# Gram products and decay matrices of the head two ahead, moved under the scan

## The chip, the cores and the metric

One core of a Trainium2 chip runs the whole program. The metric is device time in microseconds (us), the median of several executions. The program is one diffusion-transformer layer over 1024 sample tokens and 256 prompt tokens (1280 in all, ten blocks of 128). The change touches only its DeltaNet stage, the function `phase_heads`, which in the kernel before runs from about 166 to 1420 us of the profiled execution.

## The reference, cut to what matters

For each of 8 heads, q, k and v come from a projection, a five-tap convolution over tokens and a SiLU. For each direction (forward, backward) the tokens are cut into chunks and

```
diff  = cum[i] - cum[j]                       # cumulated log decays
tmat  = I + beta_i * (k_i . k_j) * exp(diff)  # strictly lower part
wk,uv = solve(tmat, [beta*gamma*k, beta*v])   # unit triangular
a_qk  = (q_i . k_j) * exp(diff)               # lower part with diagonal
scan over chunks:
  u = uv - wk @ s
  o = gamma * (q @ s) + a_qk @ u
  s = exp(g_end) * s + k_dec.T @ u
```

The two directions are added, normalised, and multiplied with SiLU(z). Forward and backward chains are independent, and so are sample and prompt tokens.

## The kernel before, in words

The kernel uses chunks of 128 tokens: 8 blocks of sample tokens and 2 of prompt tokens. Heads are a software pipeline. The loop is `for h in heads` with `h` from -2 to 7. In step `h` the kernel scans head `h`, prepares the rest of head `n = h+1`, and begins head `m = h+2`. Every engine has its own in-order queue with that same loop, and the queues meet only at semaphores.

**The scan of head h** (`scan` on TensorE, `under_scan` on ScalarE and VectorE) has 8 rounds. Round i works on sample block i forward and block 7-i backward; four prompt units are appended to rounds 1 to 4 by `scan_rounds`. A unit needs, in turn: a product of K with the state (L1084), VectorE's right-hand side (L1448), a product with the inverse (L1099), ScalarE's copy `u` (L1292), a product with the decayed keys (L1108) and VectorE's update of the state (L1459). Between these TensorE fills its time by `filler()`: 24 slices of the bf16 projections of the tiles Q and V of head h+1 and K of head h+2 (L1044), nine matmuls each (six at h=6, where only two tiles are left). Unit c uses PSUM bank c: 0 forward, 1 backward, 2 prompt. Into gaps of their queues, ScalarE puts the copies of the projections (L1241) and VectorE the convolution taps of Q and V (L1416 and L1419, five each), by a place number, two places per round: `tap(2*i)` after the right-hand sides, `tap(2*i+1)` after the state updates.

**After the scan** comes a chain for head n: VectorE transposes the inverse of the 32x32 diagonal blocks (L1499, L1500, which release `s.diag_out`), ScalarE spreads them (`y_diag`), TensorE multiplies up to 64 and 128 wide blocks in two levels, and so on up to the products QK. For head m, the step ends with the K taps, SiLU, squares, the sums SSK on TensorE (L1133), three groups of Gram products G0 to G2 (L1127, ten products of 128x128), their scaling into `mat` on VectorE (L1559, twenty operations), ScalarE's gathering of the diagonal blocks (L1404) and VectorE's transpose of them to `mat_in` (L1564). These intermediate results use PSUM banks 0 to 2 in rotation (`bank_uses`, `to_write`): a use waits until the use three places before it has been read, and the scan waits until the last three have been read.

**GpSimd** turns `mat_in` into the inverse of all diagonal blocks (`inverse(m)`, 31 steps of two operations, L992 and L995) while the next scan runs. Its queue also holds the bf16 low parts of the weight tiles (`low`, L171). Before, the one of V stands after step 2 of the inverse, the one of K after step 12, and the one of Z behind it; at h=5 there is no K tile left, and Z alone stands behind the inverse. Behind these come the decay matrices `at` of the next head (L962, L964).

Of the kernel before, what the change touches and what calls it, by code (L numbers as in the profile page):

```python
# [16 lines left out]
ALU = mybir.AluOpType  # L17
ACT = mybir.ActivationFunctionType
# [12 lines left out]
C = 128  # L31
# [724 lines left out]
def scan_rounds():  # L756

    r = [[(0, i, 0, True, i < NB_S - 1), (1, NB_S - 1 - i, 1, True, i < NB_S - 1)] for i in range(NB_S)]
    for i, (t, d, state_in) in enumerate(((8, 0, False), (9, 0, True), (9, 1, False), (8, 1, True))):
        r[1 + i].append((2, t, d, state_in, True))  # L760
    return r


# [10 lines left out]
def bank_uses():  # L774

    uses = []
    for h in range(-2, H):
        n, m = h + 1, h + 2
        now = []
        if 0 <= n < H:  # L780
            now += ["SSQ", "KT0", "KT1", "KT2", "L1V0", "L1V1", "L1E0", "L1E1", "VT0", "VT1", "VT2", "L2V00", "L2V01", "L2V10", "L2V11"]
        if h >= 0:
            now += ["OT0", "OT1", "OT2"]
        if 0 <= n < H:
            now += ["L2F00", "L2F01", "L2F10", "L2F11", "QK0", "QK1", "QK2"]
        if m < H:
            now += ["SSK", "G0", "G1", "G2"]
        uses += [(h, u) for u in now]
    return uses

# [12 lines left out]
def phase_heads(K, outer):  # L803
# [3 lines left out]
    with ExitStack() as st:  # L807
# [66 lines left out]
        s.mat_clamp = K.sem("h_mat_clamp")  # L874
        s.mat_exp = K.sem("h_mat_exp")
        s.mat = K.sem("h_mat")
        s.mat_d = K.sem("h_mat_d")
        s.min = K.sem("h_min")
        s.o_sq = K.sem("h_o_sq")
# [27 lines left out]
        with nc.Block() as block:  # L907
# [47 lines left out]
            def _(pool):  # L955
# [56 lines left out]
                for h in heads:  # L1012
                    n, m = h + 1, h + 2
                    if is_head(n):
                        decays_at(n)
                        scaled_q(n)
                    if is_head(n + 1):
                        low(("Q", n + 1))
                    if is_head(m):
                        decays_mat(m)  # L1020
                    late = [t for t in (("K", m + 1), ("Z", n + 1)) if is_head(t[1])]
                    if is_head(m):
                        inverse(m, {2: [t for t in (("V", n + 1),) if is_head(t[1])], 12: late[:1] if len(late) == 2 else []})
                        for t in late[-1:]:
                            low(t)
                    elif n + 1 == H:
                        low_pair(K, pool, q0 + 2 * H, "u")

            @block.tensor
            def _(pe):  # L1030
# [20 lines left out]
                def to_write(h, name):  # L1051
# [3 lines left out]
                        pe.wait_ge(s.read_act if read_by_act(last[1]) else s.read_dve, READ_NUMBER[last])  # L1055
                    return bank[:, i % 3, :]

                def scan(h):
                    tiles = tiles_under_scan(h)
                    total, gap = 72 * len(tiles), 0  # L1060
# [6 lines left out]

                    for last in [x for x in USES if x[0] < h][-3:]:
                        pe.wait_ge(s.read_act if read_by_act(last[1]) else s.read_dve, READ_NUMBER[last])
                    if h:  # L1070
                        pe.wait_ge(s.of, 3 * h)
                    for b in range(3):
# [3 lines left out]
                    for i, units in enumerate(ROUNDS):  # L1076
                        for un in units:
                            c, t, d, state_in, state_out = un
                            if not state_in:
                                continue  # L1080
                            if LATEST[un]:
                                pe.wait_ge(s.state, len(WRITES) * h + WRITES[LATEST[un][0]] + 1)
                            sv = state[:, d if c < 2 else 2 + d, :]
                            pe.matmul(bank[:, c, 0:C], blk(kt[:, h % 2], t), sv, start=True, stop=True).then_inc(s.ks, 1)  # L1084
                        for un in units:
                            c, t, d, state_in, state_out = un
                            if state_in:
                                pe.matmul(o_out(t), qg[:, d, t * C:(t + 1) * C], state[:, d if c < 2 else 2 + d, :], start=False, stop=False, skip_group_check=True)
                        filler()
                        if i == 0:  # L1090
                            pe.wait_ge(s.lev_dve, 9 * h + 9)
                            pe.wait_ge(s.lev_act, 9 * h + 9)
                            pe.wait_ge(s.vt, h + 1)
                        for un in units:
                            c, t, d, state_in, state_out = un
                            if state_in:
                                pe.wait_ge(s.rhs, len(READS) * h + READS[un] + 1)
                            rhs = r[:, c, :] if state_in else vt[:, d, t, :]
                            pe.matmul(bank[:, c, C:2 * C], y[:, d, t, :], rhs, start=True, stop=True).then_inc(s.yr, 1)  # L1099
                        filler()  # L1100
                        if i == 0:
                            pe.wait_ge(s.kd, h + 1)
                            pe.wait_ge(s.at, 3 * (h + 1))
                        for un in units:
                            c, t, d, state_in, state_out = un
                            pe.wait_ge(s.u, len(UNITS) * h + UNIT[un] + 1)
                            if state_out:
                                pe.matmul(bank[:, c, 2 * C:3 * C], kd[:, d, t, :], u[:, c, :], start=True, stop=True).then_inc(s.kdu, 1)  # L1108
                        for un in units:
                            c, t, d, state_in, state_out = un  # L1110
                            mm = pe.matmul(o_out(t), at[:, d, t, :], u[:, c, :], start=False, stop=True, skip_group_check=True)
                        if i == NB_S - 1:
                            mm.then_inc(s.scan_end, 1)
                        filler()
# [66 lines left out]
                for h in heads:  # L1181
# [39 lines left out]
                    if is_head(m):  # L1221
                        pe.wait_ge(s.sq_k, m + 1)
                        rw = raw[:, CONV["K", m] % 2]
                        sums(h, "SSK", lambda t: rw[:, 2 + off(t):2 + off(t) + C])
                        for g in range(3):
                            products(h, f"G{g}", kt[:, m % 2], kt[:, m % 2])

            @block.scalar
            def _(act):
# [42 lines left out]
                def under_scan(h):  # L1272
# [6 lines left out]
                    for j, t in enumerate(tiles):  # L1279
# [5 lines left out]
                        if t[0] == "V":  # L1285
                            place = at_round(3 * j + 2)
                            work[place] += [(silu_of, ("Q", t[1])), (squares_q, t[1])]
                    for i, units in enumerate(ROUNDS):
                        if h >= 0:
                            for c, t, d, state_in, state_out in units:  # L1290
# [2 lines left out]
                                               scale=bp[:, h % 2, 1, t:t + 1] if d else 1.0).then_inc(s.u, 1)  # L1293
                        for do, *args in work.get(i, ()):
                            do(*args)

                def y_diag(n):
                    act.wait_ge(s.diag_out, n + 1)
# [35 lines left out]
                for h in heads:  # L1334
# [51 lines left out]
                    if is_head(m):  # L1386
# [11 lines left out]
                        for d in range(2):  # L1398
                            act.wait_ge(s.mat_clamp, 2 * m + d + 1)
                            act.activation(mat[:, d], mat[:, d], ACT.Exp).then_inc(s.mat_exp, 1)  # L1400
                        act.wait_ge(s.mat, m + 1)
                        for b in range(4):
                            p = slice(32 * b, 32 * b + 32)
                            i = act.activation(mat_d[p, 0:2 * NB, :], mat[p, :, :, p].rearrange("p d t c -> p (d t) c"), ACT.Copy)  # L1404
                        i.then_inc(s.mat_d, 1)

            @block.vector
            def _(dve):
# [15 lines left out]
                def to_read(h, name):  # L1424
                    dve.wait_ge(s.full, USE[h, name] + 1)
                    return bank[:, USE[h, name] % 3, :]

                def under_scan(h):
                    taps = {}
                    for j, t in enumerate([x for x in tiles_under_scan(h) if x[0] != "K"]):  # L1430
# [2 lines left out]
                            taps.setdefault(min(first + w, 16), []).append((t, w))  # L1433

                    def tap(place):
                        for t, w in taps.get(place, ()):
                            conv_tap(t, w)

# [55 lines left out]
                for h in heads:  # L1494
# [47 lines left out]
                    if is_head(m):  # L1542
# [8 lines left out]
                        dve.drain()  # L1551
                        dve.scalar_tensor_tensor(out=nbg[:, m % 2, :], in0=bp[:, m % 2, 0, :], scalar=-1.0, in1=K.gamma[:, 0, m, :], op0=ALU.mult, op1=ALU.mult)
                        dve.tensor_tensor(skb[:, m % 2, :], bp[:, m % 2, 0, :], sk[:, m % 2, :], ALU.mult).then_inc(s.k_scal, 1)
                        dve.wait_ge(s.mat_exp, 2 * m + 2)
                        for g, (t0, tn) in enumerate(GROUPS):
                            b = quad(to_read(h, f"G{g}"))
                            for t in range(tn):
                                for d in range(2):
                                    dve.scalar_tensor_tensor(out=mat[:, d, t0 + t, :], in0=b[:, t, :], scalar=bp[:, m % 2, d, t0 + t:t0 + t + 1],  # L1559
                                                             in1=mat[:, d, t0 + t, :], op0=ALU.mult, op1=ALU.mult)  # L1560
                            dve.drain().then_inc(s.read_dve, 1)
                        dve.sem_inc(s.mat, 1)
                        dve.wait_ge(s.mat_d, m + 1)
                        dve.transpose(mat_in[:, :, :], mat_d[:, :, :].rearrange("p b j -> p j b")).then_inc(s.min, 1)  # L1564

# [1245 lines left out]
```

## Time and profile before

| what | value |
|---|---|
| median of 3 runs | 3422.78 us (3421.05 to 3424.36) |
| the profiled execution | 3416.46 us, its span 3414.6 us |
| mean granted TensorE clock | 0.892 |
| TensorE matmul busy | 2838.9 us, 83% of the span |
| VectorE, ScalarE, GpSimd busy | 1316.7, 1119.8, 1238.4 us |
| one step of the head loop | about 146.5 us |

A time of the profile is counted from the start of the span. A profiled execution that ends 6.3 us below the median is one execution; sums made from its rows are carried over to the median as differences.

### The profile page before, as it was taken

How to read it: one execution, taken by the hardware profiler on the slowest of the kernel's cores; microseconds unless marked ns; L12 is line 12 of the kernel's file. 1: busy time of each engine (PE TensorE's matmuls, PEld its weight loads, DVE VectorE, ACT ScalarE, POOL GpSimd, SP SyncE). 2: the span in 40 equal slices, each digit the busy share in tenths (PEclk: the TensorE clock that was granted, in tenths of full speed). 3: DMA queues.
4: the chain of work that ended last, by engine and by line, in shares of the span. 5: the costliest groups of instructions: out<-in, count | busy, mean ns of one | idle time of the engine just before them, and what ended most of it. 6: DMA issues, size and time to landing. Idle time of an engine off the chain costs nothing. (4 is left out here: it accounts for less than half of the span.)

```text
span 3414.6 us, 45867 instructions
## 1 busy us (share of the span) xinstructions
PE 2838.9 (83%) x17857; PEld 1809.6 (53%) x18113; DVE 1316.7 (39%) x1820; ACT 1119.8 (33%) x1863; POOL 1238.4 (36%) x1451
## 2 busy tenths in 40 slices
PE   5665868778586877497999897898989999999996
PEld 2233645556465566345776675444545555555554
DVE  5133444444444454614767764534121111111112
ACT  4124344353534425124444453411142101111122
POOL 1145626455263553006757652133311111111121
PEclk8776879788687887789999998999999999999998
DMA  7520111110211101312332433534101111111111
GB/s 263 182 74 29 43 40 53 36 68 15 76 53 36 62 15 55 102 56 74 85 87 81 127 89 99 195 102 134 43 25 43 39 41 37 43 43 37 43 33 67
DMA packets 244519, 241.19 MB, mean 71 GB/s; under 512 B 26285, under 2 KB 216286, under 8 KB 241014
## 3 DMA queue, kind: packets, MB, share of 16 engines
q1 hardware_dynamic: 231238, 207.32, 19.7%
q10 hardware_dynamic: 11520, 21.01, 1.6%
q0 software_dynamic: 1584, 10.49, 0.8%
q8 instruction: 113, 1.85, 0.2%
q14 instruction: 64, 0.52, 0.1%
HBM read 191.12 MB, written 43.45 MB: 69 GB/s over the span
## 5 line engine op out<-in xcount | busy, mean ns | idle before, releaser
L171 POOL TENSOR_TENSOR w_pair<-w_raw,w_pair 128x1024 bf16<-128x1024 f32 (+1 forms) x156 | 353.7, 2267 | 1367.1 <-ACT w_pair L166 1365.4
L182 PE MATMUL t_out<-hn,w_pair 128*128 128x512 bf16 (+1 forms) x3102 | 572.6, 344 | 16.9 <-DVE hn L2711 10.6
L1044 PE MATMUL bank<-hn,w_pair 128*128 128x512 bf16 (+1 forms) x2250 | 461.9, 356 | 30.9 <-POOL w_pair L171 15.5
L182 PEld LDWEIGHTS t_out<-hn,w_pair 128*128 128x128 bf16 x3168 | 311.0, 98 | 278.1 <-issue 18.9
L182 PE MATMUL t_out<-ys,w_pair 128*128 128x512 bf16 (+1 forms) x2118 | 392.8, 344 | 10.6 <-PEq L2352 8.4
L1044 PEld LDWEIGHTS bank<-hn,w_pair 128*128 128x128 bf16 x2304 | 232.3, 102 | 209.0 <-issue 39.3
L2047 PE MATMUL s_banks<-hn,w_pair 128*128 128x512 bf16 (+1 forms) x1677 | 314.3, 344 | 2.9 <-issue 0.2
L182 PEld LDWEIGHTS t_out<-ys,w_pair 128*128 128x128 bf16 x2160 | 212.0, 98 | 186.5 <-issue 11.6
L166 ACT ACTIVATE w_pair<-w_raw 128x1024 bf16<-128x1024 f32 x156 | 163.8, 1051 | 425.3 <-PE t_out L182 317.8
L182 PE MATMUL b_out<-ys,w_pair 128*128 128x512 bf16 (+1 forms) x1129 | 215.5, 352 | 41.2 <-DVE ys L2447 30.3
L2047 PEld LDWEIGHTS s_banks<-hn,w_pair 128*128 128x128 bf16 x1728 | 169.5, 98 | 136.9 <-issue 2.2
L2728 DVE TENSOR_TENSOR t_sq<-t_out,t_sq 128x1280 f32<-128x1280 f32 x22 | 32.8, 1492 | 463.9 <-PE t_out L182 463.9
L182 PEld LDWEIGHTS b_out<-ys,w_pair 128*128 128x128 bf16 x1152 | 114.5, 100 | 142.1 <-issue 30.4
L995 POOL TENSOR_TENSOR inv_x<-inv_x,inv_step 128x31 f32<-128x31 f32 (+15 forms) x248 | 166.4, 671 | 35.7 <-issue 0.7
L992 POOL TENSOR_TENSOR inv_step<-mat_in,inv_x 128x31 f32<-128x31 f32 (+15 forms) x248 | 147.4, 595 | 36.4 <-issue 3.7
L2488 DVE SCALAR_TENSOR_TENSOR merged<-t_out,mod,merged 128x1024 f32 (+1 forms) x48 | 40.2, 880 | 271.3 <-PE t_out L182 271.3
L1133 PE MATMUL bank<-ones,raw 128*128 128x1 f32 x160 | 35.4, 353 | 105.2 <-ACT raw L1391 105.2
L2673 ACT ACTIVATE ys<-t_sq 128x1280 f32 x22 | 27.9, 1269 | 263.7 <-DVE t_sq L2728 263.7
L2142 ACT ACTIVATE gate_ring<-s_banks 128x512 f32<-128x512 f32 (+1 forms) x72 | 37.7, 524 | 208.9 <-PE s_banks L2047 208.9
L182 PE MATMUL s_bank<-hn,w_pair 128*128 128x512 bf16 (+1 forms) x564 | 105.0, 347 | 1.0 <-issue 0.4
L1292 ACT ACTIVATE u<-bank 128x128 f32<-128x128 f32 x80 | 22.0, 275 | 248.5 <-PE bank L1099 248.5
L971 POOL TENSOR_TENSOR qg<-qg,q_ch 128x1024 f32<-128x1024 f32 (+1 forms) x32 | 48.1, 1538 | 150.5 <-ACT qg L1363 150.5
(407 smaller groups left out, 4568.7 us busy)
## 6 DMA issues: line engine op xcount, KB each, us to landing
w_raw<-in_w_in SPq DMA_DIRECT2D x56, 512.0 KB, 4.3
w_ada_rows<-in_w_ada SPq DMA_DIRECT2D x24, 1024.0 KB, 5.4
w_raw<-in_w_gu SPq DMA_DIRECT2D x44, 512.0 KB, 3.8
hn<-scratch_g SPq DMA_DIRECT2D x24, 640.0 KB, 5.7
scratch_g<-gate_ring ACTq DMA_DIRECT2D x48, 256.0 KB, 2.1
mat<-scratch_cum SPq DMA_DIRECT2D x16, 640.0 KB, 4.8
at<-scratch_cum SPq DMA_DIRECT2D x16, 640.0 KB, 4.8
qg<-scratch_cum SPq DMA_DIRECT2D x16, 640.0 KB, 7.5
```

The costliest lines, as they stand in the source:

```text
L166: act.activation(K.w_pair[:, slot, 0, 0:kt, :], K.w_raw[:, slot, 0:kt, :], ACT.Copy).then_inc(K.w_high, 1)
L171: pool.tensor_tensor(K.w_pair[:, slot, 1, 0:kt, :], K.w_raw[:, slot, 0:kt, :], K.w_pair[:, slot, 0, 0:kt, :], ALU.subtract).then_inc(K.w_l ...
L182: mm = pe.matmul(out[:, c0:c0 + cn], K.w_pair[:, slot, w, k, :], x[:, a, k, c0:c0 + cn], start=i < 3, stop=i >= 9 * kt - 3)
L971: i = pool.tensor_tensor(qg[:, d, t0:t0 + tn], qg[:, d, t0:t0 + tn], qt[:, p0:p0 + tn], ALU.mult)
L992: pool.tensor_tensor(tmp, mat_in[:, j, j + 1:32].unsqueeze(2).to_broadcast([P, a, b]), x[:, j:j + 1, 0:b].to_broadcast([P, a, b]), ALU.mult)
L995: i = pool.tensor_tensor(x[:, j + 1:32, 0:b], x[:, j + 1:32, 0:b], tmp, ALU.subtract)
L1044: mm = pe.matmul(bank[:, 6 + n % 2, 0:cn], K.w_pair[:, slot, w, k, :], K.hn[:, a, k, c0:c0 + cn], start=i == 0, stop=i == 23)
L1133: mm = pe.matmul(b[:, t:t + 1], src(t), K.ones[:, 0:1], start=True, stop=True)
L2047: mm = pe.matmul(out, K.w_pair[:, slot, wv, k, :], K.hn[:, a, k, c0:c0 + cn], start=i == 0, stop=i == 3 * KT - 1)
L2142: i = act.activation(out, bank[:, 6 + n % 2, 0:cn], ACT.Sigmoid if t < GATES else ACT.Copy)
L2488: i = dve.scalar_tensor_tensor(out=v, in0=out[:, a:a + n], scalar=K.mod[:, bass.ds(j + gate * KT, 1), c:c + 1].rearrange("p o c -> p (o c) ...
L2728: dve.tensor_tensor(a, out[1][:, 0:T], sg, ALU.mult).then_inc(s_a, 1)
```

## The change

`scan_rounds` appends the four prompt units to rounds 3 to 6. The uses G0 to G2 leave the bank rotation. For m = 1 to 7 the Gram products are issued inside the scan that follows: group 0 in PSUM bank 2 before the scan's first matmul, groups 1 and 2 behind the first filler of rounds 0 and 1, each behind a wait for VectorE's reading of the group before. VectorE scales group g at place g (0, 1, 2) and transposes the diagonal blocks at place 4; ScalarE gathers them at the end of its work of round 1. GpSimd's low part of V moves ahead of the inverse. For m = 0 all stays where it was. The core of the diff:

```
-        r[1 + i].append((2, t, d, state_in, True))
+        r[3 + i].append((2, t, d, state_in, True))
...
         if m < H:
-            now += ["SSK", "G0", "G1", "G2"]
+            now += ["SSK"]
...
                     if is_head(m):
-                        inverse(m, {2: [t for t in (("V", n + 1),) if is_head(t[1])], 12: late[:1] if len(late) == 2 else []})
+                        if is_head(n + 1):
+                            low(("V", n + 1))
+                        inverse(m, {12: late[:1] if len(late) == 2 else []})
...
+                def gram(m, g):
+                    pe.wait_ge(s.gram_read, 3 * m + g)
+                    t0, tn = GROUPS[g]
+                    for t in range(tn):
+                        mm = pe.matmul(bank[:, 2, t * C:(t + 1) * C], blk(kt[:, m % 2], t0 + t), blk(kt[:, m % 2], t0 + t), start=True, stop=True)
+                    mm.then_inc(s.gram, 1)
...
+                    with_gram = is_head(h + 1)
+                    if with_gram:
+                        gram(h + 1, 0)
                     if h:
                         pe.wait_ge(s.of, 3 * h)
...
                         filler()
+                        if with_gram and i < 2:
+                            gram(h + 1, 1 + i)
+                        if i == 3 and with_gram:
+                            pe.wait_ge(s.gram_read, 3 * (h + 2))
...
                         sums(h, "SSK", lambda t: rw[:, 2 + off(t):2 + off(t) + C])
-                        for g in range(3):
-                            products(h, f"G{g}", kt[:, m % 2], kt[:, m % 2])
+                        if h == -2:
+                            last = USES[USE[h, "SSK"]]
+                            pe.wait_ge(s.read_act, READ_NUMBER[last])
+                            for g in range(3):
+                                gram(m, g)
...
+                    if h >= 0 and is_head(h + 1):
+                        work.setdefault(1, []).append((diagonal, h + 1))
...
+                def diagonal(m):
+                    act.wait_ge(s.mat, m + 1)
+                    for b in range(4):
+                        p = slice(32 * b, 32 * b + 32)
+                        i = act.activation(mat_d[p, 0:2 * NB, :], mat[p, :, :, p].rearrange("p d t c -> p (d t) c"), ACT.Copy)
+                    i.then_inc(s.mat_d, 1)
...
+                def matrix(m, g):
+                    if g == 0:
+                        dve.wait_ge(s.mat_exp, 2 * m + 2)
+                    dve.wait_ge(s.gram, 3 * m + g + 1)
+                    b, (t0, tn) = quad(bank[:, 2, :]), GROUPS[g]
+                    for t in range(tn):
+                        for d in range(2):
+                            dve.scalar_tensor_tensor(out=mat[:, d, t0 + t, :], in0=b[:, t, :], scalar=bp[:, m % 2, d, t0 + t:t0 + t + 1],
+                                                     in1=mat[:, d, t0 + t, :], op0=ALU.mult, op1=ALU.mult)
+                    dve.drain().then_inc(s.gram_read, 1)
+                    if g == 2:
+                        dve.sem_inc(s.mat, 1)
+
+                def diagonal_blocks(m):
+                    dve.wait_ge(s.mat_d, m + 1)
+                    dve.transpose(mat_in[:, :, :], mat_d[:, :, :].rearrange("p b j -> p j b")).then_inc(s.min, 1)
...
                     def tap(place):
+                        if h >= 0 and is_head(h + 1) and place < 5:
+                            if place < 3:
+                                matrix(h + 1, place)
+                            elif place == 4:
+                                diagonal_blocks(h + 1)
```

## Rows read from the trace of the kernel before

**Rows 1.** Stretches of the head loop: length, busy time (and instructions) by engine, clock.
```profile
500.50:646.60 146.10, 109.34 (x861) 82.72 (x869) 67.51 (x111) 61.36 (x115) 70.20 (x78) 0.82 0.15 49
1086.50:1233.20 146.70, 110.40 (x861) 83.12 (x869) 67.48 (x111) 61.32 (x115) 70.07 (x78) 0.80 0.15 48
```

**Rows 2.** Order of time, end of step 1 and start of scan 2: start, us, engine.
```profile
631.54 4.43 PE L1133 MATMUL bank<-ones,raw 128*128 128x1 f32 x20 [13.14 <-ACT raw L1391]
635.83 4.28 PE L1127 MATMUL bank<-k_ch 128*128 128x128 f32 x20
636.01 0.27 ACT L1394 ACTIVATE k_log<-bank,eps 128x10 f32<-128x10 f32 x1 [3.22 <-PE bank L1133]
637.88 2.41 ACT L1400 ACTIVATE mat<-mat 128x1280 f32<-128x1280 f32 x2
640.33 5.68 DVE L1559 SCALAR_TENSOR_TENSOR mat<-bank,beta_n,mat 128x128 f32<-128x128 f32 x20 [1.74 <-ACT mat L1400]
646.17 2.97 ACT L1404 ACTIVATE mat_d<-mat 32x640 f32<-32x640 f32 x4 [5.87 <-DVEq L1562]
646.67 1.06 PE L1073 MATMUL bank<-zero_bf 128*128 128x512 bf16 x2 [6.55 <-DVEq L1561]
649.17 1.94 DVE L1564 STREAM_TRANSPOSE mat_in<-mat_d 128x1024 f32<-128x1024 f32 x1 [3.16 <-ACT mat_d L1404]
651.17 0.95 POOL L985 MEMSET inv_x<- 128x1024 f32 x1 [29.60 <-DVE mat_in L1564]
```

**Rows 3.** The same view, where the inverse and scan 2 end.
```profile
655.00 2.13 POOL L171 TENSOR_TENSOR w_pair<-w_raw,w_pair 128x1024 bf16<-128x1024 f32 x1
704.14 0.25 POOL L995 TENSOR_TENSOR inv_x<-inv_x,inv_step 128x31 f32<-128x31 f32 x1
704.70 6.39 DVE L1419 SCALAR_TENSOR_TENSOR v_ch<-raw,conv_w_t,v_ch 128x1284 f32<-128x1284 f32 x3
711.00 1.97 DVE L1499 STREAM_TRANSPOSE inv_z<-inv_x 128x1024 f32<-128x1024 f32 x1
714.86 1.91 ACT L1302 ACTIVATE inv_y<-inv_z 32x320 f32<-32x320 f32 x4 [2.46 <-DVEq L1501]
722.25 0.69 PE L1120 MATMUL bank<-ident,k_ch 128*128 128x128 f32 x2 [10.01 <-ACTq L1348]
```

**Rows 4.** The same view of scan 6, the last with an inverse under it.
```profile
1237.71 0.95 POOL L985 MEMSET inv_x<- 128x1024 f32 x1 [29.58 <-DVE mat_in L1564]
1290.16 1.50 POOL L995 TENSOR_TENSOR inv_x<-inv_x,inv_step 128x31 f32<-128x31 f32 x1
1291.70 2.00 DVE L1499 STREAM_TRANSPOSE inv_z<-inv_x 128x1024 f32<-128x1024 f32 x1
```

**Rows 5.** GpSimd's inverse beside VectorE's taps, scan 6.
```profile
1265.43 0.68 POOL L995 TENSOR_TENSOR inv_x<-inv_x,inv_step 128x252 f32<-128x252 f32 x1
1267.00 1.73 POOL L995 TENSOR_TENSOR inv_x<-inv_x,inv_step 128x247 f32<-128x247 f32 x1
1266.26 1.96 DVE L1419 SCALAR_TENSOR_TENSOR q_ch<-raw,conv_w_t,q_ch 128x1284 f32<-128x1284 f32 x1
```

**Rows 6.** TensorE and ScalarE in rounds 0 to 2 of scan 2.
```profile
652.01 2.11 PE L1044 MATMUL bank<-hn,w_pair 128*128 128x512 bf16 x9
656.78 0.61 PE L1084 MATMUL bank<-state,k_ch 128*128 128x128 f32 x4
664.41 0.60 ACT L1241 ACTIVATE raw<-bank 128x512 f32<-128x512 f32 x1 [3.62 <-PE bank L1044]
664.87 0.83 PE L1084 MATMUL bank<-state,k_ch 128*128 128x128 f32 x6
```

**Rows 7.** Granted clock about the start of scan 2 (columns as in rows 1).
```profile
631.50:639.50 8.00, 7.96 (x37) 7.96 (x38) 0.50 (x4) 4.67 (x7) 0.00 (x0) 0.50 0.01 2
639.50:642.50 3.00, 0.62 (x5) 0.42 (x4) 2.16 (x8) 0.79 (x1) 0.00 (x0) 0.98 0.00 0
643.50:649.50 6.00, 2.83 (x11) 2.42 (x13) 2.72 (x10) 2.94 (x4) 0.00 (x0) 0.50 0.00 0
649.50:656.50 7.00, 7.00 (x38) 3.91 (x37) 2.71 (x5) 0.75 (x3) 4.36 (x9) 0.97 0.00 0
```

More of the change, by code:

```diff
@@ L876, in phase_heads @@
         s.mat = K.sem("h_mat")
+        s.gram = K.sem("h_gram")
+        s.gram_read = K.sem("h_gram_read")
         s.mat_d = K.sem("h_mat_d")
@@ L1400, in _ @@
                             act.activation(mat[:, d], mat[:, d], ACT.Exp).then_inc(s.mat_exp, 1)
[L1401 to L1405, printed above, removed]
+                        if h == -2:
+                            diagonal(m)
             @block.vector
@@ L1553, in _ @@
                         dve.tensor_tensor(skb[:, m % 2, :], bp[:, m % 2, 0, :], sk[:, m % 2, :], ALU.mult).then_inc(s.k_scal, 1)
[L1554 to L1564, printed above, removed]
+                        if h == -2:
+                            for g in range(3):
+                                matrix(m, g)
+                            diagonal_blocks(m)
 def phase_s5(K):
```

## The prediction, before the changed kernel was run

> **What bounds the kernel now.** I read the page first: TensorE is busy for 83% of the span, but that is a mean over stages. The stretches by head show that in the stage touched it works about 110 of 146.5 us [rows 1], so each step holds some 36 us in which the chain between engines sets the time, and a shorter chain shortens the step. Then I read the order of time of one step, for the wait that ends last before each late start. There are two such places.
>
> The scan starts late because of VectorE. TensorE is idle for 6.6 us before its zeroing matmuls at 646.67, until VectorE has scaled the last Gram group (twenty operations, 640.33 to 646.01) [rows 2]. Nothing else in that row's place is late: the sums SSK had been read by ScalarE at about 636.35.
>
> The second place is behind the scan. Everything for the next head hangs on the transposes of the inverse, which start at 711.00 [rows 3]. Two things must be there: the inverse, whose last operation ends at 704.39, and VectorE itself, which ends its V taps at 711.0. Now VectorE comes last, and the inverse has 6.6 us to spare. The same 6.6 stands in scans 0 to 5. In scan 6 the inverse ends at 1291.66 and the transpose starts at 1291.70 [rows 4]: no slack. From the transposes on the chain runs through ScalarE (spreading starts at 714.86, released by VectorE) and TensorE (10 us idle until 722.25, released by ScalarE) [rows 3], up to SSK. None of it was waiting for the end of the scan, so it keeps its length of 636.35 + 146.65 - 711.00 = 72.0 us from the start of the transposes to SSK read.
>
> **The change, part by part.**
>
> *Start of the scan.* Removed from the path: from SSK read (636.35) to 646.67, 10.3 us a head, seven times. What is late next is SSK's reading itself, the last of the three uses that the scan waits for. Both bounds: it can't start before 636.35, and VectorE and ScalarE, whose small operations end at 638.5 and 640.3, are asked only from 639 on.
>
> *Gram products inside the scan.* Twenty matmul passes took 4.28 us at half clock (0.20 each); in warm stretches a pass of this shape takes 0.11 (the four of L1084 and the four behind them take 0.45 each before the next begins) [rows 2, 6]. Group 0 goes ahead of the scan: 8 passes, 1.6 us cold. Groups 1 and 2: 8 and 4 passes, 0.9 and 0.45 warm. VectorE's 20 operations of 0.284 are the same work at another place.
>
> *When `mat_in` is ready.* This is the term that decides, since the inverse starts from it. I lay out scan 2 with SSK read at 636.4. Group 0 to 638.0, zeroing (0.85) to 638.85, K products (0.85) to 639.7, Q products 0.45 to 640.15, filler 1.95 to 642.1. VectorE's right-hand sides end at 640.3, when the exponentials of `mat` are ready too (ScalarE, 637.88 + 2.41); then eight scalings, 2.3 us, to 642.65. Group 1 waits for that (0.55 us) and ends at 643.6. Inverse product, filler, key product, output product, filler: 0.45 + 1.95 + 0.45 + 0.45 + 1.95, to 648.85. VectorE does matrix 1 from 647.5 to 649.8, so the right-hand sides of round 1 end at 650.45, before TensorE needs them (651.8). Group 2 to 651.85; matrix 2 to 653.2. Round 1, without its prompt unit, reaches the K products of round 2 at about 656.4, against 664.87 now [rows 6]. ScalarE must first copy the projection chunk that ends 0.6 us before that (in place of the 664.41 row), to 656.45, and only then gathers the diagonal blocks: four operations, 2.97 us [rows 2], to 659.45. VectorE is through with its right-hand sides by then and waits at place 4, transposes in 1.95, and GpSimd starts at 661.5. Now it starts at 651.17 [rows 2]. So the inverse starts 10.3 us later, although the scan starts 10.3 us earlier: 20.6 us are lost within the scan.
>
> What this wait holds up: behind VectorE's wait at place 4 stand the state updates of round 2, behind ScalarE's gathering the copies `u` of round 2. TensorE loses about half a microsecond each; that lies in the scan, which I show below to have cover.
>
> Bounds for this term: 9.3 later (no cost from ScalarE's chunk copy and a warm clock throughout) and 13 (first round at half clock: nine filler matmuls at 0.43 instead of 0.21, twice 0.45 more for the small ones). The clock was at 0.50 for 8 us from the first SSK matmul and then rose to full; it fell again in TensorE's idle time and rose once more 3 us into the scan [rows 7]. With the scan following SSK at once, I put the rise at 639.6, as in that row, and take 10.3.
>
> *The inverse's own length.* Its run of scan 2 lasts 53.2 us, with the low parts of V and K in it. V's goes ahead: GpSimd was idle there (29.6 us before L985 [rows 2]), so it costs nothing, and 2.13 + 0.15 us leave the inverse. But VectorE's taps slow it. An operation of 0.68 takes 1.73 when a tap of VectorE runs beside it [rows 5]. Now three V taps fall behind the inverse's end [rows 3]; shifted by 10 us it has all ten beside it, as scan 6 has already. That run took 1291.66 - 1237.71 = 53.95 with one low part in it [rows 4], which is what scans 0 to 5 will have. Bounds: the three further taps cost nothing (50.9) or their full length of about 1.56 each (55.6); I take 53.95, a measured run with the same contents. The Trainium skill (SBUF — State Buffer, section "SBUF: two separate sides") says that the port pair which VectorE and GpSimd share is an exclusive lock held for the whole instruction and that "the other fully blocks". The stretching of rows 5 agrees in kind; by the full block of a tap the three would cost 4.7 instead of 3.05, and the sum would be 10 us more than mine.
>
> *Sum for scans 0 to 5.* The inverse ends at 661.5 + 53.95 = 715.45, the transposes start at 715.5, against 711.00: 4.5 us later a head, in the frame in which the SSK before is fixed. Six times: 27.
>
> *Scan 6.* Fillers are six matmuls, so rounds are shorter and the chunk copy falls earlier. The same layout gives `mat_in` at 1243.7 instead of 1237.7, 6.0 later. The inverse loses V's low part and has all taps already: 51.7. It ends at 1295.4, 3.7 later than the transposes now [rows 4].
>
> *The rest.* The scan is off the path now: it ends some 5 us earlier than before (start 10.3 earlier; grams, half a microsecond of wait, and perhaps 2 us of waiting for K's low part, which stands behind step 12 of a later inverse, are added), so VectorE would be free at about 706, 9 us before the inverse. The prompt units two rounds later hide in that cover, and they free bank 2 for the Gram groups; if it went, they would cost what they did in the old rounds, nothing more. In scan 7 nothing but their place changes: 0. GpSimd's `at` matrices, now behind an inverse that ends after the scan, finish 9 us after the transposes instead of 8, and ScalarE takes them up 20 us after the transposes: 0. The weight loads on SP's queue behind GpSimd's low parts get later by up to 10 us and are used 100 us later: 0.
>
> Total 27 + 4 = 31 us. The profiled execution (3416.46) would be 3447.5; carried to the median of the runs, 3422.8 + 31 = 3454.
>
> **The rivals.**
>
> *A. The scan stays the bound behind it and the shorter start is kept.* Then the transposes come 5 to 6 us earlier a head, about 38 in all: 3385. This is the other side. It decides itself at the inverse's end: it must come before about 706, which wants `mat_in` at 652 instead of 661.5 or an inverse of 44 us. For it: spans on GpSimd are rough. Against: scan 6 shows VectorE starting 0.04 us behind the inverse's end, and the gathering can't precede round 1. Chance 0.07.
>
> *B. The inverse binds, but barely.* All low bounds together: 9.3 - 2.3 + 0 - 6.6 = 0.4 a head, with scan 6 about 5 us: 3427. For it: the taps may find the inverse's small operations. Against: scan 6's last four stretched operations are of the smallest shapes. Chance 0.06 for a total within 7 us of before.
>
> *C. The early rounds run slower than laid out* (cold clock, a full block by each tap, waits between VectorE and ScalarE in rounds 0 to 2): 13 - 2.3 + 4.7 - 6.6 = 8.8 a head, 3480. Chance 0.12 for over 3474.
>
> *D. The change doesn't bring the scan forward*, because a wait I hold to be early is the last after all, while the inverse still moves: 10 us more for each of seven heads, 3525. Against: all other waits of `scan` are for work that ended over 25 us before. Chance 0.03.
>
> **How the numbers follow.** My forecast, the inverse as the new bound at 3 to 7 us a head, has 0.72: 3454, its own range 3440 to 3470. B and C are its tails. Holding eight of ten, and leaving most of A and D outside: 3433 to 3475. A measurement of this kernel can tell about 0.2%, 7 us. Faster: A, and a little of B: 0.08. Within: 0.05. Slower: 0.87.
>
> **What would show it.** Right: VectorE's first inverse transpose is released by GpSimd in all seven scans, with 7 to 12 us of idle time before it (now none); GpSimd's first memset starts about 25 us behind ScalarE's `k_log` instead of 15; TensorE starts within 1 us of that `k_log`; the step is 151 us long. Wrong: transposes still ready when VectorE ends its taps, or a memset under 20 us behind `k_log`; then A holds. If the chain from the transposes to SSK changes its 72 us, a part of it waited for the end of the scan, and my assumption that it keeps its length fails.

## The result and the profile after

The changed kernel takes 3466.14 us (median of 4 runs, 3464.76 to 3470.42), the kernel before in the same comparison 3421.91 (4 runs). The ratio is 1.0132, 95% interval 1.0114 to 1.0149: slower, by 44 us. The profiled executions are 3466.68 and 3416.46, 50.2 apart. Six of those 50 belong to the choice of executions: the one of before lies 5.5 under its median. Where microseconds of one place are told below, they come from the profiled pair.

The stretch of one head step, in the view by windows (length, busy time and instructions of PE, PEld, DVE, ACT, POOL, clock, DMA), answers to [rows 1]:

```profile
656.30:809.80 153.50, 112.58 (x871) 83.28 (x870) 69.16 (x112) 61.16 (x115) 73.56 (x78) 0.79 0.14 46
```

146.7 us have become 153.5. No engine's busy time rose by more than 3.4 us; the rest of the 6.9 is waiting. The same places as in [rows 2], step 1 to scan 2, now in order of time:

```profile
653.88 0.27 ACT L1424 ACTIVATE k_log<-bank,eps 128x10 f32<-128x10 f32 x1 [3.21 <-PE bank L1151]
654.43 2.04 PE L1066 MATMUL bank<-k_ch 128*128 128x128 f32 x8 [0.59 <-ACTq L1425]
656.27 1.49 PE L1087 MATMUL bank<-zero_bf 128*128 128x512 bf16 x3
658.92 2.15 DVE L1462 SCALAR_TENSOR_TENSOR mat<-bank,beta_n,mat 128x128 f32<-128x128 f32 x8
665.48 2.15 DVE L1462 SCALAR_TENSOR_TENSOR mat<-bank,beta_n,mat 128x128 f32<-128x128 f32 x8
670.84 1.13 DVE L1462 SCALAR_TENSOR_TENSOR mat<-bank,beta_n,mat 128x128 f32<-128x128 f32 x4 [2.45 <-PE bank L1066]
674.77 0.60 ACT L1262 ACTIVATE raw<-bank 128x512 f32<-128x512 f32 x1 [3.11 <-PE bank L1048]
675.26 2.96 ACT L1324 ACTIVATE mat_d<-mat 32x640 f32<-32x640 f32 x4
678.25 1.98 DVE L1470 STREAM_TRANSPOSE mat_in<-mat_d 128x1024 f32<-128x1024 f32 x1 [1.99 <-ACT mat_d L1324]
680.29 0.95 POOL L987 MEMSET inv_x<- 128x1024 f32 x1 [39.87 <-DVE mat_in L1470]
```

TensorE starts 0.55 us behind the start of `k_log`, as laid out: the front of the scan is 10 us earlier against `k_log`. But GpSimd's memset comes 26.4 us behind that `k_log`, where it came 15.2 behind before. The end of the same scan, against [rows 3]:

```profile
704.83 4.02 PE L1048 MATMUL bank<-hn,w_pair 128*128 128x512 bf16 x9 [4.14 <-POOL w_pair L171]
723.10 5.15 DVE L1446 SCALAR_TENSOR_TENSOR v_ch<-raw,conv_w_t,v_ch 128x1284 f32<-128x1284 f32 x3
733.78 0.25 POOL L997 TENSOR_TENSOR inv_x<-inv_x,inv_step 128x31 f32<-128x31 f32 x1
734.06 1.93 DVE L1548 STREAM_TRANSPOSE inv_z<-inv_x 128x1024 f32<-128x1024 f32 x1 [5.81 <-POOL inv_x L997]
737.87 1.90 ACT L1332 ACTIVATE inv_y<-inv_z 32x320 f32<-32x320 f32 x4 [7.55 <-DVEq L1550]
```

VectorE's first inverse transpose is now released by GpSimd, after 5.81 us of idle time; before there was none. This is the new wait. VectorE itself ends its taps at 728.25, 74.4 us behind `k_log`, where it ended them 75.0 behind before: of the 10 us by which the scan starts earlier, 0.6 are left at its end. Of the 9 us that went within the scan, 4.14 are TensorE's wait for the low part of K (the first of these rows). The same row stands in all seven scans: 6.10 in scan 0, 5.81 or 5.82 in scans 1 to 5, and in scan 6, against [rows 4]:

```profile
1341.61 1.93 DVE L1548 STREAM_TRANSPOSE inv_z<-inv_x 128x1024 f32<-128x1024 f32 x1 [10.65 <-POOL inv_x L997]
```

The last place is one that the prediction had priced at nothing: the K taps near the end of step 2, first the rows of the kernel before, then of after.

```profile
765.97 2.94 DVE L1416 TENSOR_SCALAR k_ch<-raw,conv_w_t 128x1284 f32<-128x1284 f32 x1
768.99 6.46 DVE L1419 SCALAR_TENSOR_TENSOR k_ch<-raw,conv_w_t,k_ch 128x1284 f32<-128x1284 f32 x4
```

```profile
789.01 2.95 DVE L1443 TENSOR_SCALAR k_ch<-raw,conv_w_t 128x1284 f32<-128x1284 f32 x1
791.24 2.70 POOL L171 TENSOR_TENSOR w_pair<-w_raw,w_pair 128x1024 bf16<-128x1024 f32 x1
792.04 8.14 DVE L1446 SCALAR_TENSOR_TENSOR k_ch<-raw,conv_w_t,k_ch 128x1284 f32<-128x1284 f32 x4
800.22 1.27 ACT L1279 ACTIVATE k_ch<-k_ch 128x1284 f32<-128x1284 f32 x1 [10.68 <-DVE k_ch L1446]
```

Four taps take 8.14 instead of 6.46, and GpSimd's low part of V (L171) stands at their beginning. It is one of them that is longer. The first of the four one step earlier:

```profile
638.53 3.25 DVE L1446 SCALAR_TENSOR_TENSOR k_ch<-raw,conv_w_t,k_ch 128x1284 f32<-128x1284 f32 x1
```

3.25 us, while the other three take 1.56 each, as all four did before. ScalarE's SiLU waits for these taps (10.68 us), so they are on the path: from the end of the last K tap to `k_log` it is 7.22 us in every step of both kernels.

The step, in the three pieces of the prediction (scan 2 of each kernel):

| piece | before | after | difference | forecast |
|---|---|---|---|---|
| `k_log` to the start of the inverse | 15.16 | 26.41 | +11.25 | +10.3 |
| inverse start to the transposes | 59.83 | 53.77 | -6.06 | -5.8 |
| transposes to the next `k_log` | 71.67 | 73.34 | +1.67 | 0 |
| sum | 146.66 | 153.52 | +6.86 | +4.5 |

Over the whole profiled pair: 3.0 us up to the `k_log` of the loop's step -1, 42.8 in steps 0 to 5, 4.1 in scan 6, 0.4 behind it: 50.3.

### The profile page after: what moved, and what is told of

Same layout as the page of the kernel before. It is cut to its first block and busy times, and to the rows that moved or that the text cites. A ratio compares the mean times of both kernels' runs of the same rounds, so it can differ in the third digit from the quotient of the medians.

```text
span 3464.9 us, 46131 instructions
## 1 busy us (share of the span) xinstructions
PE 2869.5 (83%) x18113; PEld 1813.7 (52%) x18113; DVE 1323.4 (38%) x1820; ACT 1118.6 (32%) x1863; POOL 1265.8 (37%) x1451
## 5 line engine op out<-in xcount | busy, mean ns | idle before, releaser
L171 POOL TENSOR_TENSOR w_pair<-w_raw,w_pair 128x1024 bf16<-128x1024 f32 (+1 forms) x156 | 359.9, 2308 | 1366.9 <-ACT w_pair L166 1365.1
L182 PE MATMUL t_out<-hn,w_pair 128*128 128x512 bf16 (+1 forms) x3168 | 576.1, 345 | 13.5 <-DVE hn L2753 10.6
L1048 PE MATMUL bank<-hn,w_pair 128*128 128x512 bf16 (+1 forms) x2304 | 480.1, 361 | 44.1 <-POOL w_pair L171 35.2
L182 PEld LDWEIGHTS t_out<-hn,w_pair 128*128 128x128 bf16 x3168 | 311.1, 98 | 278.2 <-issue 18.8
L994 POOL TENSOR_TENSOR inv_step<-mat_in,inv_x 128x31 f32<-128x31 f32 (+15 forms) x248 | 167.7, 676 | 36.1 <-issue 2.3
L1138 PE MATMUL bank<-ident,k_ch 128*128 128x128 f32 x80 | 14.9, 326 | 125.6 <-ACTq L1378 125.6
L987 POOL MEMSET inv_x<- 128x1024 f32 x8 | 7.6, 952 | 296.6 <-DVE mat_in L1470 296.6
```

Of the source, the lines that this page charges most:

```text
L171: pool.tensor_tensor(K.w_pair[:, slot, 1, 0:kt, :], K.w_raw[:, slot, 0:kt, :], K.w_pair[:, slot, 0, 0:kt, :], ALU.subtract).then_inc(K.w_l ...
L182: mm = pe.matmul(out[:, c0:c0 + cn], K.w_pair[:, slot, w, k, :], x[:, a, k, c0:c0 + cn], start=i < 3, stop=i >= 9 * kt - 3)
L994: pool.tensor_tensor(tmp, mat_in[:, j, j + 1:32].unsqueeze(2).to_broadcast([P, a, b]), x[:, j:j + 1, 0:b].to_broadcast([P, a, b]), ALU.mult)
L1048: mm = pe.matmul(bank[:, 6 + n % 2, 0:cn], K.w_pair[:, slot, w, k, :], K.hn[:, a, k, c0:c0 + cn], start=i == 0, stop=i == 23)
```

## The experiments

Theory 1: the inverse on GpSimd is the new bound behind the scan, and the low part of V costs VectorE 1.7 us on the path. Rivals: the lengthened scan sets the time; the low part is hidden by GpSimd's idle time; the extra time behind the transposes has another cause. Times are medians; the ratio is to the runs of before beside them (3420.05 in the first four, 3419.57 in the next four, 3420.93 in the last).

**The low part of V ahead, alone.** On the kernel before:

```
-                        inverse(m, {2: [t for t in (("V", n + 1),) if is_head(t[1])], 12: late[:1] if len(late) == 2 else []})
+                        if is_head(n + 1):
+                            low(("V", n + 1))
+                        inverse(m, {12: late[:1] if len(late) == 2 else []})
```

> The kernel before with one part of the change: GpSimd's low part of V stands ahead of the inverse instead of behind its step 2. Theory 1 (the low part, now issued at once behind the decay matrices, runs beside VectorE's K taps, which are on the path): the four K taps take about 8.1 us instead of 6.5 in each of the steps -1 to 5, 7 x 1.7 = 12 us slower, less about 2 us for the first inverse, which is waited for and gets shorter: 3422 + 10 = 3432. Rival (the cover of idle GpSimd makes the move free, as predicted): 3420 to 3422, K taps 6.5 us.

Measured 3433.61, ratio 1.0043 (1.0029 to 1.0057). The K taps, at the end of step 2:

```profile
774.51 2.70 POOL L171 TENSOR_TENSOR w_pair<-w_raw,w_pair 128x1024 bf16<-128x1024 f32 x1
775.31 8.14 DVE L1421 SCALAR_TENSOR_TENSOR k_ch<-raw,conv_w_t,k_ch 128x1284 f32<-128x1284 f32 x4
```

A move of one GpSimd operation of 2.13 us out of the inverse into 29.6 us of GpSimd's idle time makes the kernel 13.6 us slower. The rival falls: idle time of GpSimd is no cover against VectorE. (The inverse of scans 0 to 5 did not even get shorter, 53.2 to 53.9 us against 52.7 to 53.6.) In every second step the four taps even took 10.04, since GpSimd's decay matrices of `mat` fell on a tap too; those steps are not the longer ones, as VectorE's operation before the taps took 1.49 us there instead of 2.4 to 2.8.

The K taps are not the whole of it. The profiled execution is 17 us above that of before: 13 up to the last `k_log`, 5.5 in scan 6, 1.5 less behind it. In scan 6 the inverse ended early (48.5 us long), and what stands behind it in GpSimd's queue, the low part of Z and the decay matrices `at`, fell on VectorE's last four V taps, first in the kernel before, then here:

```profile
1284.76 3.18 DVE L1419 SCALAR_TENSOR_TENSOR v_ch<-raw,conv_w_t,v_ch 128x1284 f32<-128x1284 f32 x2
1288.37 3.19 DVE L1419 SCALAR_TENSOR_TENSOR v_ch<-raw,conv_w_t,v_ch 128x1284 f32<-128x1284 f32 x2 [0.43 <-issue]
```

```profile
1297.65 5.10 DVE L1421 SCALAR_TENSOR_TENSOR v_ch<-raw,conv_w_t,v_ch 128x1284 f32<-128x1284 f32 x2
1301.36 3.58 POOL L962 TENSOR_TENSOR at<-at,cum 128x1280 f32<-128x1280 f32 x1
1303.18 7.21 DVE L1421 SCALAR_TENSOR_TENSOR v_ch<-raw,conv_w_t,v_ch 128x1284 f32<-128x1284 f32 x2 [0.43 <-issue]
```

It is the same contention at another place, and my estimate had left it out.

**The low part of V behind the K taps.** On the changed kernel:

```
                         if is_head(n + 1):
+                            pool.wait_ge(s.conv, CONV["K", m] + 1)
                             low(("V", n + 1))
```

> The changed kernel, with GpSimd waiting for the end of VectorE's K taps before it does the low part of V; it is idle for 40 us behind that anyway. Theory 1: K taps back to 6.5 us, the step from 153.5 to 151.8 us, 12 us off the changed kernel's 3466: 3454. Rival (the extra 1.7 us behind the transposes are of another cause, such as a colder TensorE): 3466, with the K taps shorter but the time from the transposes to the sums unchanged.

Measured 3455.02, ratio 1.0103 (1.0088 to 1.0119), 11 us under the changed kernel. The end of a step:

```profile
788.90 6.45 DVE L1447 SCALAR_TENSOR_TENSOR k_ch<-raw,conv_w_t,k_ch 128x1284 f32<-128x1284 f32 x4
795.27 3.49 DVE L1597 TENSOR_SCALAR mat<-mat 128x1280 f32<-128x1280 f32 x2
795.44 2.64 POOL L171 TENSOR_TENSOR w_pair<-w_raw,w_pair 128x1024 bf16<-128x1024 f32 x1 [7.30 <-DVE k_ch L1447]
```

The taps are back at 6.45 in five of the seven steps (8.35 in steps -1 and 1, beside the decay matrices). The steps alternate between 151.0 and 152.8 us, 151.9 on average, as expected. The collision has not gone, it has moved: now VectorE's clamps of `mat` take 3.49 instead of 1.55, where ScalarE's SiLU, squares and logarithm are still between them and the path.

**A shorter inverse.** On the changed kernel:

```
-                    for j in range(31):
+                    for j in [*range(13), *range(22, 31)]:
```

> The changed kernel with steps 13 to 21 of the 31 of the block inverse left out, so its inverses are not the reference's; about 9 x 1.57 = 14 us less on GpSimd a head. Theory 1 (the inverse is the new bound behind the scan, with VectorE idle for 5.8 us before the transposes in scans 0 to 5 and 10.6 in scan 6): the gain is that idle time and no more, 6 x 5.8 + 10.6 = 45 us, plus 14 for the first inverse: about 3407. Rival (the lengthened scan, with its Gram products and its wait for K's low part, sets the time): under 15 us of gain, 3452 or more.

Measured 3405.36, ratio 0.9956 (0.9940 to 0.9971). Scan 2 ends like this:

```profile
695.66 4.82 DVE L1446 SCALAR_TENSOR_TENSOR v_ch<-raw,conv_w_t,v_ch 128x1284 f32<-128x1284 f32 x3
700.40 1.99 DVE L1548 STREAM_TRANSPOSE inv_z<-inv_x 128x1024 f32<-128x1024 f32 x1
```

No idle time is left before the transposes, and the kernel gains 61 us, where theory 1 had 59. The sum agrees better than its parts: the first inverse gave 14, as expected; a step gained 6.8 and not 5.8, because VectorE also ends its taps 0.6 us earlier and the piece behind the transposes is 0.4 shorter; scan 6 gained 5.6 and not 10.6, because the low part of Z and the decay matrices `at` again fell on the V taps there. What is shown is that the inverse set the time. The longer scan, with its Gram products and the wait for K's low part, costs nothing as long as the inverse ends later.

The run also shows how little the front of the change was worth. With the inverse out of the way the transposes start 73.8 us behind `k_log`, 1.2 us earlier than before and not the 5 to 6 of rival A; with the K taps still disturbed, the step is 146.7 us, that of before.

**The prompt units two rounds later, alone.** On the kernel before:

```
-        r[1 + i].append((2, t, d, state_in, True))
+        r[3 + i].append((2, t, d, state_in, True))
```

> The kernel before with one part of the change: the prompt units stand in rounds 3 to 6 instead of 1 to 4. Theory 1: nothing on the path moves, 3422, within 0.2%. Rival (later prompt units crowd the rounds that hold the V taps, so VectorE ends later): up to 1 us for each of 8 scans, 3430.

Measured 3416.22, ratio 0.9992 (0.9983 to 1.0002): no change that can be told.

**Gathering ahead of the chunk copy.** On the changed kernel:

```
-                        work.setdefault(1, []).append((diagonal, h + 1))
+                        work.setdefault(1, []).insert(0, (diagonal, h + 1))
...
-                        if h >= 0 and is_head(h + 1) and place < 5:
+                        if h >= 0 and is_head(h + 1) and place < 4:
                             if place < 3:
                                 matrix(h + 1, place)
-                            elif place == 4:
+                            else:
                                 diagonal_blocks(h + 1)
```

> The changed kernel, with ScalarE gathering the diagonal blocks before its copy of the projection chunk in round 1, and VectorE transposing them at place 3 instead of 4. Theory 1 (the start of the inverse sets the time, microsecond by microsecond): mat_in at 677.1 instead of 680.2 in the frame of scan 2, 3.1 us off six steps and about 1 us off scan 6: 3466 - 20 = 3446. Rival (the chunk copy or the state updates that now wait behind it lengthen the scan and eat it): 3460 to 3470.

Measured 3448.11, ratio 1.0082 (1.0065 to 1.0098): 18 us less, where 20 were expected. The step is 150.3 us instead of 153.5 and the inverse starts 3.1 earlier, so what the start of the inverse gains reaches the end in full.

**The low part of V put back.** On the changed kernel, the three lines of the first experiment replaced by the old one.

> The changed kernel with the low part of V put back behind step 2 of the inverse; Gram products and prompt units stay moved. Theory 1: the inverse is 2.3 us longer in eight heads (+18), the K taps 1.7 us shorter in seven (-12): 6 us above the changed kernel, 3472. Rival (moving the low part cost nothing and was worth its full length): 3484. The other rival (it was worth nothing, since the inverse does not bind): 3454.

Measured 3469.44, ratio 1.0142 (1.0125 to 1.0160). The K taps take 6.45 again in steps 0 to 5, the step is 153.65 us. So the two halves of this move nearly cancel in the changed kernel: 2.3 us out of the inverse, 1.7 onto the taps. It is 3 us above the changed kernel, where 6 were expected; 3 us are no more than the spread of the runs. Both rivals, some 15 away, fall.

**All in round 0.** On the changed kernel, with the wait of the second experiment:

```
-                        if with_gram and i < 2:
-                            gram(h + 1, 1 + i)
+                        if with_gram and i == 0:
+                            gram(h + 1, 1)
...
                         filler()
+                        if with_gram and i == 0:
+                            gram(h + 1, 2)
...
-                        work.setdefault(1, []).append((diagonal, h + 1))
+                        work.setdefault(0, []).append((diagonal, h + 1))
...
-                        if h >= 0 and is_head(h + 1) and place < 5:
-                            if place < 3:
-                                matrix(h + 1, place)
-                            elif place == 4:
+                        if h >= 0 and is_head(h + 1) and place < 3:
+                            if place == 0:
+                                matrix(h + 1, 0)
+                                matrix(h + 1, 1)
+                            elif place == 1:
+                                matrix(h + 1, 2)
+                            else:
                                 diagonal_blocks(h + 1)
```

> The changed kernel with Gram group 2 behind the second filler of round 0, matrices 0 and 1 both at place 0, matrix 2 at place 1, the gathering at the end of ScalarE's round 0, the transpose at place 2, and the low part of V behind the K taps. Theory 1: mat_in at about 672.6 instead of 680.2 in the frame of scan 2, the inverse ends at 726.4, VectorE is free at about 724 since K's low part is no longer waited for; the step is 153.5 - 7.6 - 1.7 = 144.2 us, 2.4 under the kernel before, in six of them; scan 6 about even: 3405 to 3410. Rival (the waits of round 0 between TensorE and VectorE for bank 2 stretch the scan as much as they bring the inverse forward): 3425 to 3440.

Measured 3408.85, ratio 0.9970 (0.9959 to 0.9982): faster than before. Between `k_log` and the inverse there are 18.8 to 19.7 us instead of 26.4, and the step is 145.0 on average (144.2 expected). In one point the layout was off: VectorE still had 6.5 to 7.1 us of idle time before the transposes, where I expected 2. The inverse is still the bound.

**And the memset ahead.** On that kernel:

```
-                    pool.wait_ge(s.min, m + 1)
                     if m:
                         pool.wait_ge(s.diag_out, m)
                     pool.memset(x[:, :, :], 0.0)
                     pool.drain()
                     pool.memset(x[:, :, :].rearrange("p i c -> p (i c)")[:, 0:32 * 32:33], 1.0)
+                    pool.wait_ge(s.min, m + 1)
```

> As the kernel with all in round 0, and GpSimd clears the inverse's buffer before it waits for mat_in instead of behind it. Theory 1: 1.1 us off each of eight heads, as long as the inverse ends behind VectorE: 8 us under that kernel, about 3398. Rival (VectorE is the bound again): the same time as that kernel.

Measured 3396.23, ratio 0.9931 (0.9919 to 0.9944). This is the fastest version, 23 us under the kernel before and 70 under the changed one. Its scan 2:

```profile
630.27 0.27 ACT L1427 ACTIVATE k_log<-bank,eps 128x10 f32<-128x10 f32 x1 [3.21 <-PE bank L1154]
647.94 1.95 DVE L1473 STREAM_TRANSPOSE mat_in<-mat_d 128x1024 f32<-128x1024 f32 x1 [2.06 <-ACT mat_d L1327]
650.06 0.24 POOL L994 TENSOR_TENSOR inv_step<-mat_in,inv_x 128x31 f32<-128x31 f32 x1 [22.61 <-DVE mat_in L1473]
702.50 1.94 DVE L1554 STREAM_TRANSPOSE inv_z<-inv_x 128x1024 f32<-128x1024 f32 x1 [4.58 <-POOL inv_x L997]
```

The step is 143.1 us on average of the six. The gain over the kernel above is 12.6 us against 8 expected. Per step, the inverse's first operation comes 1.0 us earlier behind `k_log`, the inverse is 0.5 shorter (52.6 against 53.1 from first step to last, with ten taps beside it in both), and the piece behind the transposes 0.4. Why the last two shrank is not shown. VectorE still waits 4.6 to 5.8 us for GpSimd, so another microsecond off the inverse's start should still count.

**Three V taps fewer.** On the changed kernel:

```
                         for t, w in taps.get(place, ()):
+                            if h >= 0 and t[0] == "V" and w in (1, 2, 3):
+                                continue
                             conv_tap(t, w)
```

> The changed kernel without three of the five V taps under the scan (places 13 to 15), so v is not the reference's. It tells what VectorE's taps cost the inverse beside them. Theory 1 (GpSimd's operation stands still while a tap runs, about 1.05 us a tap, and the inverse is the bound): the inverse 53.7 -> 50.6 us in seven scans, 7 x 3.1 = 22 us off the changed kernel's 3466: 3444. Full-lock rival (each tap costs its whole 1.56): 33 off, 3433. Rival without contention (GpSimd's long operations are its own): 3466, since VectorE had idle time before the transposes anyway.

Measured 3441.69, ratio 1.0067 (1.0050 to 1.0085), 24.4 us under the changed kernel. Scan 2:

```profile
672.71 0.95 POOL L987 MEMSET inv_x<- 128x1024 f32 x1 [39.88 <-DVE mat_in L1470]
723.47 1.93 DVE L1550 STREAM_TRANSPOSE inv_z<-inv_x 128x1024 f32<-128x1024 f32 x1 [6.47 <-POOL inv_x L997]
```

50.8 us from the memset to the transposes instead of 53.8. VectorE does less work and waits no less than before; it is GpSimd that got faster. Over scans 0 to 6 this stretch is 22.7 us shorter, 1.08 a tap for 21 taps: my 1.05, and not the 1.56 of a tap's full length. (The whole kernel gained 24.4, 1.16 a tap; the rest lies outside the inverse.)

## Why the prediction was right in kind and short in size

*The front of the scan.* Right. TensorE starts within 1 us of `k_log`, seven times. But I took the scan's length for nearly unchanged: VectorE was to be free about 706, 70 us behind `k_log` and 9 before the inverse's end. It was free 74.4 behind, 5.8 before the end, so the idle time missed the 7 to 12 us that I had named, in six scans of seven. As long as the inverse ends later, this costs nothing.

*When `mat_in` is ready.* Right as the deciding term, 0.95 us a head too small. The order of events in the laid-out rounds was right down to ScalarE's chunk copy just ahead of the gathering (674.77 and 675.26), and removing that order gave 18 us. TensorE was 1.2 us behind the layout when it came to the first filler (659.26). Of that, 0.7 are the eight Gram passes and the zeroing: they took 3.1 us (654.43 to 657.55), laid out with 2.45. The zeroing is three matmuls; the trace of before has a record of two of them in [rows 2], and I took their 0.85 us for the whole. Another 0.4 are the Q products, which took 0.86 and not 0.45: the granted clock rose from 0.50 to full 5.4 us behind `k_log`, and I had put that at 3.6. Against this, TensorE did not have to wait for the first scalings, for which I had laid out 0.55.

*The inverse's length.* Right: 53.95 forecast, 53.7 measured, taken from a run with the same contents and the same neighbours. The last experiment confirms the contention in it. The rule of the Trainium skill (SBUF — State Buffer, "SBUF: two separate sides") that I had weighed, an exclusive lock of the whole instruction, fits in kind. A tap's full length of 1.56 is more than the 1.08 measured. That a GpSimd operation had often run for a part of that time already would explain it; no run tests this.

*The low part of V ahead.* Wrong, and this is the step that failed: "V's goes ahead: GpSimd was idle there (29.6 us before L985), so it costs nothing". I had applied the contention in one direction only, GpSimd slowed by VectorE. The same sharing slows VectorE's K taps by 1.7 us, and these are on the path. The piece from the transposes to `k_log` grew by 2.0 us in step -1, by 2.6 in step 0 and by 1.2 to 1.7 in steps 1 to 5, 12 in all; so the 72 us did not keep their length, though not because a part had waited for the scan. The K taps have 10 of these 12. Step 0 is an exception: its taps took 8.35 us already before, and what grew by 2.8 lies ahead of them, 1.1 of it in VectorE's operation on `o_pair`, which met GpSimd's decay matrices (2.57 us instead of 1.49). The experiments with that one part, moved alone (+13.6 us) and held back behind the taps (-11.1), settle the cause.

The trace of before had shown this direction too. In [rows 5] the tap beside the inverse takes 1.96 us, not 1.56. And the first K tap depends on which engine is first, in step -1 and in step 2:

```profile
327.49 0.89 DVE L1416 TENSOR_SCALAR k_ch<-raw,conv_w_t 128x1284 f32<-128x1284 f32 x1
327.56 2.99 POOL L978 TENSOR_TENSOR mat<-mat,cum 128x1280 f32<-128x1280 f32 x1
```

```profile
764.65 3.57 POOL L978 TENSOR_TENSOR mat<-mat,cum 128x1280 f32<-128x1280 f32 x1
765.97 2.94 DVE L1416 TENSOR_SCALAR k_ch<-raw,conv_w_t 128x1284 f32<-128x1284 f32 x1
```

Started ahead of GpSimd's operation it takes 0.89 us, started behind it 2.94: the kernel before already pays 2 us a step here. The Trainium skill (SBUF — State Buffer, "SBUF: two separate sides") says it of both engines, that whichever starts first gets the shared pair for the whole instruction; these rows agree.

*What I left out.* Steps -2 and -1, about 3 us in the profiled pair. For m = 0 the Gram products wait for SSK's reading too, so the first inverse starts 3.25 us later (228.59 against 225.34) and its transposes 1.0 later; the disturbed K taps of step -1 are the rest.

*Sum.* Forecast 31; profiled pair 50. Terms: 6 x 0.95 = 6 for `mat_in`, 12 for the piece with the taps, 1 for the first inverse, make it 50. Scan 6, forecast at 3.7, took 4.1. Between the medians 44 were measured; the 6 us between 44 and 50 are spread of single executions, which I can't assign to a place.

*The rivals.* A (the scan stays the bound) fell with the idle time before the transposes, which also says that it would have needed an inverse of 53.8 - 5.8 = 48 us or less. Its 38 us of gain would not have come even so: with the short inverse the step was that of before. B and D fell with the start of the scan and the seven waits. C had the size about right and the place wrong: the first rounds cost 0.95 us a head more than laid out, and the rest of the miss lay behind the transposes.

*A reading that was off.* GpSimd's `at` matrices end 11.3 us behind the transposes before and 12.7 after, not 8 and 9, and ScalarE takes them up 27 us behind in both, not 20. The term stays at nothing.

## What to carry to other kernels

When work is taken off the front of a chain, look for what else starts from it: here the scan began 10 us earlier, but the input of the longest background task moved to a place 21 us later in it, 11 us later in all, with 6.6 us of slack to pay for it. A slot in which one engine is idle is free only if no other engine on the path shares a resource with it; price both directions of the contention, and look at what follows the moved operation in its queue. And the split pays in the other order: the part that feeds the background task first (all matrices in round 0), then the scan's own work, gave 0.3% over the kernel before, with V's low part held back behind the K taps, and clearing the task's buffer in advance another 0.4%.

## What the runs showed of the hardware

- One 2.13 us operation of GpSimd with SBUF operands lengthened one VectorE tap from 1.56 to 3.25 us, and was itself lengthened to 2.70. In the kernel with V's low part ahead alone, the four taps took 8.14 and 10.04 us in alternating steps.
- VectorE's clamp of `mat` (one SBUF tensor in, 128x1280) took 0.8 us; two of them took 1.55 us, and 3.49 beside one operation of GpSimd.
- Three fewer VectorE taps beside GpSimd's inverse made it 3.0 to 3.4 us shorter a scan, 1.08 us a tap of 1.56.
- VectorE's right-hand sides, with one input in PSUM and one in SBUF, took 0.35 us with or without an inverse beside them. VectorE's transposes of 128x1024 kept their 1.9 to 2.0 us beside GpSimd's operations too.
- A trace can hold two records of three back-to-back matmuls. In the kernel before, the record of the scan's first zeroing matmul is missing in scans 0 to 6; the three weight loads, the first 0.41 us ahead of the first record, show it.
